# Output bias of an encoder block: an addition to the loaded x tile in place of bias matmuls

### Which function is being tuned?

```python
# x (8, 4096, 1024) float32, mem (8, 256, 1024); one layer
h = rms_norm(x, g_mix)
u = h @ w_in + b_in                                  # GLU value | gate | q | k | v
y_conv = silu(layer_norm(depthwise_conv31(GLU(u))))  # 512 channels
y_attn = windowed_gqa_with_sink(rope(q), rope(k), v) # |i - j| <= 128, 512 channels
y_mix = concatenate([y_conv, y_attn])
x = x + (y_mix @ w_out + b_out)                      # b_out: 1024 values
x = x + memory_cross_attention(rms_norm(x, g_mem_q), rms_norm(mem, g_mem_kv))
x = x + swiglu(rms_norm(x, g_ffn))                   # width 2816
return rms_norm(x, g_final)
```

### What does the change do?

The padded bias tile and its matmul go. The bias row is loaded into all 128 partitions, as bfloat16, and VectorE adds it to the whole x tile of 128x1024 after that tile's load, at fixed places of its list: once ahead of the steps, at steps 5, 13, 21 and 40, and at half blocks 8, 18, 34 and 50 of the windows. The residual addition waits for this addition (`x_b`) where it waited for the load. One memset at the start goes.

```diff
-    bout_pad = sb("bout_pad", [P, D], BF16)
+    bout = sb("bout", [P, D], BF16)
...
-            wpe.wait_ge(d_mask, 32)
             bk = mix.take(o_add, 2 * n + u + 1)
...
-            pe.matmul(bk[:], ones_pad[:], bout_pad[:, c], start=True, stop=False)
             for k in range(4):
-                pe.matmul(bk[:], ymc[g % 2][:, k, t * P:(t + 1) * P], WO[:, k, c], start=False, stop=False)
+                pe.matmul(bk[:], ymc[g % 2][:, k, t * P:(t + 1) * P], WO[:, k, c], start=(k == 0), stop=False)
...
+        def biased(n):
+            xa = xr[n % NXR]
+            wdve.wait_ge(d_mask, 32)
+            wdve.wait_ge(d_xr[n % NXR], 16 * (n // NXR + 1))
+            dve.tensor_tensor(xa, xa, bout[:], ALU.add).then_inc(x_b, 1)
...
-                wdve.wait_ge(d_xr[n % NXR], 16 * (n // NXR + 1))
+                wdve.wait_ge(x_b, n + 1)
                 wdve.wait_ge(o_mm, 2 * n + u + 1)
                 residual(n, u, at["o", n, u], o_add)
...
-        dve.memset(bout_pad[:], 0.0).then_inc(c_set, 1)
...
+        biased(0)
...
+            if s_ in (5, 13, 21, 40):
+                biased((5, 13, 21, 40).index(s_) + 1)
...
+                if w + 1 < NG and hb in (8, 18, 34, 50) and 4 * w + 5 + (8, 18, 34, 50).index(hb) < NB:
+                    biased(4 * w + 5 + (8, 18, 34, 50).index(hb))
...
-        pool.dma_start(out=bout_pad[0:1, :], in_=b_out_d.unsqueeze(0)).then_inc(d_mask, 16)
+        pool.dma_start(out=bout[:], in_=b_out_d.partition_broadcast(P)).then_inc(d_mask, 16)
```

More of the change, by code:

```diff
@@ L244, in build_program @@
         sem(n) for n in ("s_sc", "s_max", "s_neg", "s_exp", "s_d1", "s_dx", "s_da", "s_rec", "s_nrm", "s_tr", "s_cp", "s_pv", "s_o"))
-    o_mm, o_add = sem("o_mm"), sem("o_add")
+    x_b, o_mm, o_add = sem("x_b"), sem("o_mm"), sem("o_add")
     m_sq, m_var, m_pow, m_xn, m_tr, m_hT, m_sc, m_max, m_neg, m_exp, m_rec, m_nrm, m_pt, m_cp, m_mm, m_add = (
@@ L1354, in pool_program @@
         pool.dma_start(out=mask[:], in_=mask_d).then_inc(d_mask, 16)
-        wpool.wait_ge(c_set, 2)
+        wpool.wait_ge(c_set, 1)
         pool.dma_start(out=bpad[0:1, :], in_=b_in_d.unsqueeze(0)).then_inc(d_bin, 16)
-        pool.dma_start(out=bout_pad[0:1, :], in_=b_out_d.unsqueeze(0)).then_inc(d_mask, 16)
+        pool.dma_start(out=bout[:], in_=b_out_d.partition_broadcast(P)).then_inc(d_mask, 16)
         wpool.wait_ge(c_pad, 2)
```

### What does the profiler show before the change?

The page is one execution under the profiler, slowest core; times in us unless marked ns, Lnnn a source line. Parts: engine busy times, 40 slices in busy tenths (PEclk is TensorE's granted clock), DMA queues, the critical chain, the costliest instruction groups (busy, mean ns, idle before and its releaser), DMA issues.

```text
span 1975.3 us, 32707 instructions; the slowest of 8 cores (1962.7 to 1975.3 us)
## 1 busy us (share of the span) xinstructions
PE 1853.7 (94%) x10928; PEld 967.9 (49%) x10928; DVE 1088.5 (55%) x2413; ACT 825.2 (42%) x1702; POOL 112.3 (6%) x206
## 2 busy tenths in 40 slices
PE   8999997677689999999999999999999999999997
PEld 5555556543344544444454444444444444444443
DVE  6566665565545636563765466555646663653432
ACT  6454441245533445443445444443444453433210
POOL 1000000000000000000000000000000000000000
PEclk9999996688889999999999999999999999999999
DMA  8568644884028977323622362344235322522542
GB/s 188 117 169 215 174 116 148 275 225 143 6 37 209 210 156 237 110 86 107 213 96 89 114 213 91 102 144 165 86 102 186 129 85 99 174 106 97 192 144 102
DMA packets 78610, 279.32 MB, mean 141 GB/s; under 512 B 7574, under 2 KB 41928, under 8 KB 59111
## 3 DMA queue, kind: packets, MB, share of 16 engines
q1 hardware_dynamic: 72959, 244.34, 36.4%
q0 software_dynamic: 4768, 31.66, 9.8%
q10 hardware_dynamic: 720, 1.23, 0.2%
HBM read 254.25 MB, written 65.10 MB: 162 GB/s over the span
## 4 chain that ended last, share of the span: by engine, by line
PE 84%; DVE 5%; issue 3%; DMA 3%; ACT 3%; POOL 0%; DVEq 0%; SPq 0%; ACTq 0%; POOLq 0%
PE pair L671 14%; PE pair L644 14%; PE pair L655 14%; PE pair L401 9%; PE pair L550 6%; PE pair L536 5%; PE pair L514 3%; PE pair L516 3%; PE pair L522 2%; PE pair L479 2%; PE pair L490 2%; DVE small L1047 2%; PE pair L464 2%; PE pair L384 2%; ACT arena L822 1%
## 5 line engine op out<-in xcount | busy, mean ns | idle before, releaser
L644 PE MATMUL pair<-arena 128*128 128x512 bf16 x1408 | 332.6, 379 | 1.6 <-DVE arena L1132 1.6
L655 PE MATMUL pair<-arena 128*128 128x512 bf16 x1408 | 332.6, 379 | 0.0
L671 PE MATMUL pair<-arena 128*128 128x512 bf16 x1408 | 322.5, 379 | 0.0
L1047 DVE TENSOR_REDUCE small<-pair 128x1 f32<-128x384 f32 (+1 forms) x256 | 128.7, 544 | 190.2 <-PE pair L467 189.9
L780 ACT ACTIVATE arena<-pair,small 128x384 bf16<-128x384 f32 (+1 forms) x256 | 144.2, 568 | 210.3 <-DVE small L1051 209.9
L1091 DVE TENSOR_TENSOR arena<-pair,arena 128x512 f32<-128x512 f32 x192 | 128.4, 688 | 169.4 <-PE pair L516 92.2
L816 ACT ACTIVATE arena<-arena 128x1024 bf16<-128x1024 f32 x87 | 92.3, 1061 | 303.1 <-DVE arena L1091 285.6
L893 ACT ACTIVATE arena<-pair 128x512 f32<-128x512 f32 x176 | 105.2, 598 | 271.6 <-PE pair L644 229.0
L401 PE MATMUL pair<-arena 128*128 128x512 bf16 (+1 forms) x1024 | 214.5, 354 | 0.0
L644 PEld LDWEIGHTS pair<-arena 128*128 128x128 bf16 x1408 | 135.7, 98 | 156.1 <-issue 1.7
L671 PEld LDWEIGHTS pair<-arena 128*128 128x128 bf16 x1408 | 134.7, 98 | 150.1 <-issue 1.2
(11 more groups left out here) (116 smaller groups left out, 2159.4 us busy)
## 6 DMA issues: line engine op xcount, KB each, us to landing
arena<-s_gu SPq DMA_DIRECT2D x77, 1024.0 KB, 4.9
arena<-x SPq DMA_DIRECT2D x64, 512.0 KB, 6.8
arena<-s_wd SPq DMA_DIRECT2D x28, 1024.0 KB, 4.8
out<-arena SPq DMA_DIRECT2D x32, 512.0 KB, 4.4
arena<-w_gate_up POOLq DMA_DIRECT2D x11, 1024.0 KB, 10.9
s_gu<-arena SPq DMA_DIRECT2D x11, 1024.0 KB, 9.9
arena<-s_wd SPq DMA_DIRECT2D x14, 768.0 KB, 4.1
s_y<-arena SPq DMA_DIRECT2D x4, 2058.0 KB
```

The source lines that it names most:

```text
L644: i = pe.matmul(bank[2 * (c % 2)][:], w4[:, 0, k, (c % 2) * P:(c % 2 + 1) * P], hTf[:, k, :], start=(k == 0), stop=(k == KC - 1))
L655: i = pe.matmul(bank[2 * (c % 2) + 1][:], w4[:, 1, k, (c % 2) * P:(c % 2 + 1) * P], hTf[:, k, :], start=(k == 0), stop=(k == KC - 1))
L671: i = pe.matmul(bank[t][:], actT[:, c, t * P:(t + 1) * P], w3[:, c - c0, :], start=(c == 0), stop=(c == NFC - 1))
L1047: i = dve.tensor_reduce(a[:, 0, hh:hh + 1], at["sc", n, pp, h2][:, 0:w1], AX.X, ALU.max)
```

### How fast was the old version?

| | |
|---|---|
| Time, median of 3 runs | 1978.82 us (1978.26 to 1979.84) |
| Profiled execution | 1976.37 us, span of its slowest core 1975.3 us |
| Spans of the 8 cores | 1962.7 to 1975.3 us |
| TensorE busy, whole span | 1853.7 us, 94% |
| VectorE busy | 1088.5 us, 55% |
| ScalarE busy | 825.2 us, 42% |
| Chain that ended last | TensorE 84%, VectorE 5%, issue 3%, DMA 3%, ScalarE 3% |
| TensorE busy, 440 to 560 us | 83.31 us of 120, granted clock 0.83 |
| TensorE busy, 560 to 850 us | 283.82 us of 290, granted clock 1.00 |
| TensorE busy, 850 to 1200 us | 345.59 us of 350, granted clock 1.00 |
| Bias matmuls (L512) | 64, the record of one 379 ns in the median |

### What happened to the run time?

New time over old: 0.9936, so faster.

The kernel with the change takes 1966.46 us in the median of 4 runs (1965.04 to 1967.35). Against the kernel before, at 1978.82 us, the ratio is 0.9936, with a 95% interval of 0.9920 to 0.9951: the kernel is faster by 0.5% to 0.8%. Disturbed runs, such as one of the kernel before that took 2176.33 us, are left out of every ratio, median and mean of this document.

What follows compares the result with a forecast made beforehand. TensorE was taken to set the pace from about 560 us on, busy 98% to 99%. Terms: -11.9 (bound stretch) - 1.5 (440 to 560 us) + 1 (early additions) + 1 (late x) = -11.4 us, so 1967.4 us, range 1963.5 to 1974.

Steps and rivals of the forecast that it cites:

- The main term: From about 560 us on, where TensorE is busy 98% to 99%: some 55 bias matmuls removed, 11.9 us gained.
- The price of a matmul: In the TensorE-bound stretch, each 512-column matmul costs 0.216 us from start to start, although its record says 0.38 us.
- The additions are hidden in the windows: VectorE gains 32 additions, some 41 us in all; in the windows they fill its idle time, nothing charged.
- The wait for x at the first tile of a window: x may land late for that tile's addition, stalling VectorE up to 2 us; 1 us charged over six windows.
- the nine matmuls ahead of 560 us: From 440 to 560 us, TensorE busy 69% and tiles waiting for one another: removing them gains 1.5 us.
- The additions there: Before 560 us, four additions may sit in a latency chain; about 1 us charged in all.

### Why was the prediction right?

The forecast was a gain of 11.4 us, 1967.4 us in a range of 1963.5 to 1974. Measured were 1966.46 us, 12.4 us below the time before the change (1978.82). The main term was right in mechanism and size; that the sum came so close is in part luck, for two smaller terms were off by 1 to 1.5 us each, and in opposite directions.

The main cause, as forecast: each bias matmul held TensorE for its pitch in windows where nothing else limits. The six windows from the second to the seventh lost 46 such matmuls and 9.80 us, 0.213 us each. With the matmuls put back and the additions kept, these windows were back at 1096.29 us (1096.15 before the change, 1086.35 with it) and the kernel at 1979.53 us. Over these windows and the first one behind its first 20 us, taking 54 matmuls out gave 11.6 us without the additions and 11.7 beside them. So the gain of the windows is the matmuls' pitch, and it is nearly all of the gain.

- **The price of a matmul is its pitch, not its record.** The prediction took 0.216 us from start to start, where the record says 0.38. By the records 64 matmuls would have been 24 us, twice what came. The Trainium skill, page "TensorE: Matmul & The Clock Gate", section "Back-to-back issue gap", gives about 216 ns for an isolated matmul of 512 columns at the full clock; the trace agrees, also for these streams, each matmul with its own weight load (eight in 1.73 us). The same section's 131 ns for a sustained stream of such pairs is not what this trace shows; the 0.216 us decides.
- **The additions are hidden in the windows.** They were priced at 41 us of VectorE in all, and those in the windows were charged nothing. They took 1.22 us each, 39 us in all. With neither matmul nor addition the six windows took 1086.29 us, with the additions 1086.35. The Trainium skill, page "VectorE: DVE Perf Modes", section "The TRN2 errata — SBUF-src ops pay a fixed extra latency per instruction", has (N + 151) / 0.96 ns for a float32 addition of two tensors, by which 1024 elements are an estimated 1224 ns; the trace agrees (1216 to 1227 ns), although the bias tile here is bfloat16.
- **The wait for x at the first tile of a window.** The loads of x were forecast to land at about the time when VectorE comes to that tile's addition, and one us was charged for six windows. Additions waited for x for 0.7 us on the slowest core, 0.6 us on one other and not at all on six, and the windows lost nothing: VectorE had idle time behind the place to catch up in. The term was too high by that 1 us.
- **The stretch ahead of the windows was mis-sized on the gain side.** The prediction gave the nine matmuls ahead of 560 us 1.5 us and the others their full pitch. The eight of the first window did give it: with them taken out and no additions, that window behind its first 20 us took 168.00 us against 169.77. The ten ahead of the windows gave nothing that can be told from scatter: all 18 together brought 1.3 to 1.6 us in the profiled executions, so the 1.5 us for the nine was too high by about its whole size. TensorE waits there often (before the change, on the slowest core, 8.2 us in three waits for one line of ScalarE alone), so that time taken out can become a wait; that it does so was not followed wait by wait.
- **The additions there were charged 1 us and cost 1.1 to 1.4**, known to half a us at best. The spans of all runs put the cost of all additions at 1.1 to 1.7 us. The most visible piece is an addition of 1.22 us ahead of a residual addition that frees a PSUM bank: TensorE waits 1.02 us for it, at the same place on every core. With what the first window gained it cancels, and the stretch from the first output projection to the second window took 314.66 us against 314.91.

The cut by stretch adds up to 10.1 us between the two profiled executions, the timed runs to 12.4. The mean of all core spans over all runs (10 of the kernel before, 4 of the one after) says 11.3 us (1972.7 to 1961.4, standard error 0.4). The rest lies within the scatter of the first 430 us and of the steps, by which the cores of one execution differ by up to 13 us (1962.7 to 1975.3 before), and the time is that of the last of them.

What stays open is small: whether the additions of the steps could be placed so that they cost nothing was not tried. Giving the tiles of the steps their matmuls back in place of their additions brought no gain (1967.34 us), so how the cost there splits between the two is not settled.

### What carries over to other kernels?

In a stretch that TensorE bounds without gaps, a constant folded in by a matmul of one useful row cost as much as any other matmul of that width (0.216 us here), and moving it to an engine with idle time paid the pitch of what went: count the matmuls by stretch and multiply by the start-to-start time. What the other engine gains is free if it has idle time shortly behind the new piece, ahead of the next result that TensorE needs; in a stretch where the engines mostly wait for one another's results, the same piece can be paid nearly in full (1.0 of 1.22 us at one place here) and a removed matmul can give nothing. So look for the place right ahead of which the engine waits, and keep new work away from instructions that free a PSUM bank.

### What did the runs show of the hardware?

The granted clock of TensorE fell to half, the 1.2 GHz level, for pieces of 3 to 17 us between about 430 and 570 us, where TensorE waits often, in all five kernels; from the second window to the end of the last it was 1.00 throughout. Where these pieces fell differed from core to core of one execution. So the same work took 121.1 to 129.4 us over the cores of the kernel before from the first output projection to the first window, with 34 us at half clock on the core that was quickest there and 44 us on the one that was slowest, while the six windows from the second to the seventh repeated to 0.4 us in 1096 (1096.03 to 1096.43). A change of 1 us is seen at once in the windows; ahead of them it needs many cores and runs.
